# In the in-projection of a hybrid encoder layer, GpSimd adds the squares of each chunk ahead of a single matmul with ones

## The chip, the cores and the metric

The kernel runs as one program on one core of one Trainium2 chip. A core has five engines with queues of their own: TensorE (PE, with its weight loads shown apart as PEld), VectorE (DVE), ScalarE (ACT), GpSimd (POOL) and SyncE (SP, which here only starts DMA transfers). They meet through semaphores. The metric is the device time of one execution in microseconds (us). The kernel before took 2768.72 us as the median of three runs, 2767.32 to 2776.0.

## The reference

One layer of a streaming encoder is computed for 1024 prompt positions and 8 x 16 sample positions, 1152 positions in all, each with 1024 features:

```python
def rmsnorm(x, g):
    xf = x.astype(jnp.float32)
    y = xf * lax.rsqrt(jnp.mean(xf * xf, axis=-1, keepdims=True) + RMS_EPS)
    return (y * g.astype(jnp.float32)).astype(x.dtype)
...
xn = rmsnorm(x, norm_mix[l])
lru_x, lru_y, swa_p, rw, gl = jnp.split(xn @ w_in[l], IN_SPLITS, axis=-1)
...
x = x + merged @ w_out[l]
x = x + cross_attn(rmsnorm(x, norm_x[l]), mk, mv, w_xq[l], w_xo[l])
f, ffn_buf = conv_ffn(rmsnorm(x, norm_ffn[l]), w_up[l], ffn_conv_w[l], w_down[l], ffn_buf)
```

Only the first of these norms is touched: for each position the sum over 1024 features of the squares of x, which scales every column of `x @ w_in`. The part of that projection at hand feeds an RG-LRU branch (a causal convolution, two gates and a linear recurrence) and the token shift of an RWKV-7 branch.

## The kernel before

Activations lie with features on the partitions: x is 8 blocks (KD) of 128 features by 1152 positions (T), and the positions are cut into 3 chunks of 384 (TC). Each float32 operand is split into a rounded part (`hi`) and a rest (`lo`), and a product is made of three matmuls: hi by hi, lo by hi, hi by lo. ScalarE makes the hi part and VectorE the lo part, of the weights (`split_hi` L157, `split_lo` L163) as of x (`round_x` L463, `rest_of_x` L549).

The projection is not normalised before the matmuls. The unscaled x goes in, and the scale by position is applied as VectorE empties each PSUM bank (`empty` L567). The scale comes in four steps: ScalarE squares the 8 blocks of a chunk into a ring of 4 buffers (`squares` L468); TensorE multiplies each by a matrix of ones, so that every partition holds the sum (`sums` L690, 8 matmuls that accumulate in the bank SUMS); ScalarE takes the root (`root` L475); VectorE inverts it (`inverse` L555).

Every engine's order is written out over the same count of *slots*. A slot is half a unit on TensorE, a unit being one tile of 128 output features by one chunk: 24 matmuls, 12 in each half (`Units.half` L170). The first two tiles go chunk by chunk, since x arrives chunk by chunk: slots 0 and 1 are tile 0 on chunk 0, slots 2 and 3 tile 1 on chunk 0, slots 4 to 7 the same on chunk 1, 8 to 11 on chunk 2. From slot 12 on each tile has its three chunks in six slots (12 to 17 tile 2, 18 to 23 tile 3, and so on). The first matmul of a unit waits for its tile's lo weights, and for one of four banks to be emptied; up to slot 11 each block of a chunk also waits for its lo part. At three slots the gate matmuls of the recurrence (`lru_gates` L698) are put in; the first come behind slot 21 and wait for VectorE's `convolve` (L626).

Weights arrive through one raw buffer, so the load of tile 3 starts when the lo part of tile 2 is made. A tile's hi part waits for TensorE to be done with the tile two before it. Three tables give the slot at which VectorE empties a unit (`EMPTIED_AT`), shifts and mixes a feature tile (`RW_AT`, `shifted` L595) and begins a tile of the recurrence (`LX_AT`).

## Time and profile before

| | |
|---|---|
| median of three runs | 2768.72 us |
| the profiled execution | 2771.12 us |
| its span, first to last instruction | 2769.3 us |
| TensorE (matmuls) busy | 2556.8 us, 92% |
| VectorE busy | 1554.0 us, 56% |
| ScalarE busy | 964.6 us, 35% |
| GpSimd busy | 307.1 us, 11% |

The span is one execution as the hardware profiler saw it; 1.8 us lie around it. The busy times are sums over the whole span, while the change touches its first 80 us or so: what counts there is what each engine waits for. Times in the rows below are from the start of the span. A duration runs to the end of the instruction, and the next one on the same engine can start a little before it.

### The profile page before, as it was taken

The page shows a single profiled execution, that of the slowest core. Times are in us where ns is not written, and L with a number is a line of the kernel's source. Part 1 is how long each engine was busy: PE and PEld are TensorE (multiplying, and loading weights), DVE is VectorE, ACT ScalarE, POOL GpSimd, SP SyncE. Part 2 cuts the span into 40 slices and gives each one's busy share as a digit, 9 for nine tenths or more (in the row PEclk, how much of TensorE's full clock was granted, in tenths as well). Part 3 has the DMA queues.
Part 4 walks back from the last instruction along what each step waited for, and adds up shares of the span by engine and source line. Part 5 has one row for each costly group of instructions (what it writes and reads, how often), then busy time and mean ns, then how long its engine had stood idle before and what let it go on. Part 6 is the DMA issues. An engine that isn't in the chain of part 4 may idle for free. (4 is left out here: it accounts for less than half of the span.)

```text
span 2769.3 us, 48761 instructions
## 1 busy us (share of the span) xinstructions
PE 2556.8 (92%) x20214; PEld 2399.9 (87%) x20214; DVE 1554.0 (56%) x2419; ACT 964.6 (35%) x1498; POOL 307.1 (11%) x587
## 2 busy tenths in 40 slices
PE   8999798686999999995899996899999999999997
PEld 7999766475899999993899995789999899999997
DVE  5665356667344544444665422558854788368863
ACT  5332056322123222222313301345433544345542
POOL 0111123300000000000001200011111211123320
PEclk9999899798999999997999998999999999999999
DMA  4222345554322223222765326643344433443343
GB/s 152 65 65 82 121 171 208 170 155 128 119 82 88 75 88 115 70 79 76 241 204 180 109 87 219 191 153 130 125 139 153 140 126 125 147 164 130 127 126 97
DMA packets 225100, 361.43 MB, mean 131 GB/s; under 512 B 46368, under 2 KB 163488, under 8 KB 224096
## 3 DMA queue, kind: packets, MB, share of 16 engines
q1 hardware_dynamic: 212496, 333.92, 37.7%
q0 software_dynamic: 6144, 21.24, 2.1%
q8 instruction: 161, 2.64, 0.4%
q10 hardware_dynamic: 6240, 3.15, 0.4%
q14 instruction: 59, 0.48, 0.1%
HBM read 275.77 MB, written 83.38 MB: 130 GB/s over the span
## 5 line engine op out<-in xcount | busy, mean ns | idle before, releaser
L2065 PE MATMUL ffn_bank<-ffn_shared_x_hi,ffn_shared_w_hi 128*128 128x384 f32 x1248 | 421.5, 338 | 16.5 <-DVE ffn_shared_w_lo L2055 7.1
L2065 PE MATMUL ffn_bank<-ffn_shared_x_lo,ffn_shared_w_hi 128*128 128x384 f32 x1248 | 419.0, 336 | 0.0
L2065 PE MATMUL ffn_bank<-ffn_shared_x_hi,ffn_shared_w_lo 128*128 128x384 f32 x1248 | 418.8, 336 | 0.0
L2048 ACT CAST ffn_shared_w_hi<-ffn_shared_w_raw 128x1024 fp32r<-128x1024 f32 (+1 forms) x228 | 234.6, 1030 | 428.3 <-PE ffn_bank L2065 385.5
L2065 PE MATMUL mix_bank<-mix_operand,mix_w_hi 128*128 128x384 f32 x1344 | 346.5, 337 | 30.8 <-DVE mix_operand L2245 29.8
L2055 DVE TENSOR_TENSOR ffn_shared_w_lo<-ffn_shared_w_raw,ffn_shared_w_hi 128x1024 fp32r<-128x1024 f32 (+1 forms) x228 | 272.8, 1197 | 173.9 <-ACT ffn_shared_w_hi L2048 173.9
L2065 PEld LDWEIGHTS mix_bank<-mix_operand,mix_w_hi 128*128 128x128 f32 x1344 | 244.3, 189 | 34.6 <-DVE mix_w_lo L2055 22.6
L2065 PEld LDWEIGHTS ffn_bank<-ffn_shared_x_hi,ffn_shared_w_hi 128*128 128x128 f32 x1248 | 236.1, 189 | 19.5 <-issue 13.5
L2065 PEld LDWEIGHTS ffn_bank<-ffn_shared_x_hi,ffn_shared_w_lo 128*128 128x128 f32 x1248 | 235.9, 189 | 0.8 <-issue 0.3
L2065 PEld LDWEIGHTS ffn_bank<-ffn_shared_x_lo,ffn_shared_w_hi 128*128 128x128 f32 x1248 | 235.7, 189 | 0.0
L2065 PE MATMUL mix_bank<-mix_operand,mix_w_lo 128*128 128x384 f32 x672 | 225.4, 335 | 0.0
L185 PE MATMUL delta_dense<-x_hi,win_win_hi 128*128 128x384 f32 x576 | 215.6, 374 | 9.8 <-PEq L109 6.0
L185 PE MATMUL delta_dense<-x_lo,win_win_hi 128*128 128x384 f32 x576 | 196.6, 341 | 0.0
L185 PE MATMUL delta_dense<-x_hi,win_win_lo 128*128 128x384 f32 x576 | 196.6, 341 | 0.0
L185 PE MATMUL inproj_dense<-x_hi,win_win_hi 128*128 128x384 f32 x528 | 181.5, 344 | 9.6 <-DVE x_lo L552 9.5
L185 PE MATMUL inproj_dense<-x_hi,win_win_lo 128*128 128x384 f32 x528 | 179.2, 339 | 0.0
L185 PE MATMUL inproj_dense<-x_lo,win_win_hi 128*128 128x384 f32 x528 | 179.2, 339 | 0.0
L2065 PE MATMUL ffn_bank<-ffn_h_lo,ffn_shared_w_hi 128*128 128x384 f32 x528 | 176.4, 334 | 0.0
L2065 PE MATMUL ffn_bank<-ffn_h_hi,ffn_shared_w_hi 128*128 128x384 f32 x528 | 176.4, 334 | 0.0
L2065 PE MATMUL ffn_bank<-ffn_h_hi,ffn_shared_w_lo 128*128 128x384 f32 x528 | 176.4, 334 | 0.0
L185 PEld LDWEIGHTS delta_dense<-x_hi,win_win_hi 128*128 128x128 f32 x576 | 109.5, 190 | 23.1 <-issue 15.5
L2065 PEld LDWEIGHTS mix_bank<-mix_operand,mix_w_lo 128*128 128x128 f32 x672 | 127.0, 189 | 0.4
(366 smaller groups left out, 4768.2 us busy)
## 6 DMA issues: line engine op xcount, KB each, us to landing
ffn_shared_w_raw<-in_w_up SPq DMA_DIRECT2D x132, 512.0 KB, 3.4
win_win_raw<-in_w_in SPq DMA_DIRECT2D x52, 512.0 KB, 4.0
ffn_shared_w_raw<-in_w_down SPq DMA_DIRECT2D x48, 512.0 KB, 3.5
scratch_gates<-delta_gates SPq DMA_DIRECT2D x72, 192.0 KB, 4.2
mix_pieces<-scratch_gates SPq DMA_DIRECT2D x72, 192.0 KB, 3.2
ffn_shared_w_raw<-in_w_xo SPq DMA_DIRECT2D x24, 512.0 KB, 3.5
scratch_features<-prepare_a_r_b_k POOLq DMA_DIRECT2D x12, 768.0 KB, 4.3
ffn_shared_w_raw<-in_w_down SPq DMA_DIRECT2D x24, 384.0 KB, 3.1
```

The costliest lines, as they stand in the source:

```text
L185: mm = pe.matmul(self.bank(u, banks), w[j % 2][:, k, :], x[:, k, col:col + n], start=(k == 0 and i == 0), stop=(k == KD - 1 and i == 2), s ...
L2048: act.copy(self.hi[j % self.splits][:, 0:kt], self.raw[j % self.raws][:, 0:kt]).then_inc(self.rounded, 1)
L2055: dve.tensor_tensor(self.lo[s][:, 0:kt], self.raw[j % self.raws][:, 0:kt], self.hi[s][:, 0:kt].bitcast(F32), ALU.subtract).then_inc(self.r ...
L2065: mm = pe.matmul(bank, w[s][:, k, :], x, start=(start and k == 0 and i == 0), stop=(stop and k == kt - 1 and i == 2), skip_group_check=True)
```

## The change

GpSimd gets 21 additions, 7 for each chunk, which add the eight squares into one of two new buffers (`add_squares`). TensorE then does one matmul with ones for each chunk in place of eight. ScalarE's squares wait for GpSimd's additions in place of TensorE's matmuls before they reuse a buffer of the ring. The sums move from behind slots 1, 5 and 9 to behind slots 5, 9 and 13; the inverses from slots 3, 7 and 11 to 6, 10 and 14; the first six emptied banks from slots 4, 8 and 12 to 6, 10 and 14; the shift of feature tiles 0 and 1 from slot 12 to 14; and the last root from ahead of ScalarE's slot loop to slot 11.

```diff
--- before.py
+++ after.py
@@ -362,6 +362,8 @@
         prompt, samples = (lambda x: x[:, 0:SEQ]), (lambda x: x[:, SEQ:T].rearrange("p (b s) -> p b s", b=NB))
         padded = xp[:, 3 + SEQ:PAD].rearrange("p (b s) -> p b s", b=NB)
         sq = [sb(f"square{i}", [P, TC]) for i in range(4)]
+        square_sum = [sb(f"square_sum{i}", [P, TC]) for i in range(2)]
+        added = lambda n: (KD - 1) * (n // KD) + max(n % KD, 1)
         ZP = 1 + SEQ + NB * (1 + NS)
         z = [sb(f"z{s}", [P, ZP]) for s in range(2)]
         diff, out = [sb(f"difference{s}", [P, ZP - 1]) for s in range(2)], [sb(f"mixed{s}", [P, T]) for s in range(2)]
@@ -373,8 +375,8 @@
         lx = [j for j, (kind, _) in enumerate(kinds) if kind == "lx"]
         ly_tiles = [j for j, (kind, _) in enumerate(kinds) if kind == "ly"]
         END = dense.last[len(kinds) - 1] + 1
-        RW_AT = {f: max(dense.last[rw[f]] + 1, 12) for f in range(NRW)}
-        EMPTIED_AT = {0: 4, 1: 4, 2: 8, 3: 8, 4: 12, 5: 12} | {u: s + 1 for s, (u, second) in dense.half_at.items() if second and 12 <= s + 1 <= END and u >= 6}
+        RW_AT = {f: max(dense.last[rw[f]] + 1, 14) for f in range(NRW)}
+        EMPTIED_AT = {0: 6, 1: 6, 2: 10, 3: 10, 4: 14, 5: 14} | {u: s + 1 for s, (u, second) in dense.half_at.items() if second and 12 <= s + 1 <= END and u >= 6}
         LX_AT = {f: dense.last[lx[f]] + 1 for f in range(KM)}
         at = lambda times, slot: [f for f in sorted(times) if times[f] == slot]
         with nc.Block() as block:
@@ -436,6 +438,19 @@
                 pool.memset(env["eps"][:, 1:2], GN_EPS).then_inc(S("eps_set"), 1)
                 for s in range(2):
                     pool.memset(z[s][:, 0:1], 0.0).then_inc(S("padding_zero"), 1)
+                def add_squares(c):
+                    total = square_sum[c % 2]
+                    if c >= 2:
+                        pool.wait_ge(S("summed"), c - 1)
+                    for k in range(1, KD):
+                        n = c * KD + k
+                        pool.wait_ge(S("squares"), n + 1)
+                        if k > 1:
+                            pool.wait_ge(S("added"), added(n - 1))
+                        first = sq[(n - 1) % 4] if k == 1 else total
+                        pool.tensor_tensor(total[:], first[:], sq[n % 4][:], ALU.add).then_inc(S("added"), 1)
+                for c in range(NTC):
+                    add_squares(c)
                 pool.wait_ge(S("shift_in"), 16)
                 for slot in range(END + 12):
                     for f in at(RW_AT, slot + 5):
@@ -469,11 +484,11 @@
                     for k in range(KD):
                         n = c * KD + k
                         if n >= 4:
-                            act.wait_ge(S("summed"), n - 3)
+                            act.wait_ge(S("added"), added(n - 4))
                         act.activation(sq[n % 4][:], xt[:, k, cols(c)], ACT.Square).then_inc(S("squares"), 1)
 
                 def root(c):
-                    act.wait_ge(S("summed"), KD * (c + 1))
+                    act.wait_ge(S("summed"), c + 1)
                     act.activation(rs[:, cols(c)], SUMS[:, 0:TC], ACT.Sqrt, scale=1.0 / D, bias=env["eps"][:, 0:1]).then_inc(S("roots"), 1)
 
                 def rates_first():
@@ -519,10 +534,11 @@
                     else:
                         root(c - 1)
                     squares(c)
-                root(NTC - 1)
                 for slot in range(END + 9):
                     if slot in dense.hi_at and slot < END:
                         dense.split_hi(act, dense.hi_at[slot])
+                    if slot == 11:
+                        root(NTC - 1)
                     if slot == LX_AT[0] - 6:
                         rates_first()
                     if slot == LX_AT[0] - 3:
@@ -664,8 +680,8 @@
                 for slot in range(END + 9):
                     if slot in (3, 7):
                         rest_of_x((slot + 1) // 4)
-                    if slot in (3, 7, 11):
-                        inverse(slot // 4)
+                    if slot in (6, 10, 14):
+                        inverse(slot // 4 - 1)
                     for u in at(EMPTIED_AT, slot):
                         empty(u)
                     for f in at(RW_AT, slot):
@@ -688,12 +704,10 @@
                 operands = {"x": (xh, xl)}
 
                 def sums(c):
-                    for k in range(KD):
-                        n = c * KD + k
-                        pe.wait_ge(S("squares"), n + 1)
-                        if c and k == 0:
-                            pe.wait_ge(S("roots"), c)
-                        pe.matmul(SUMS[:, 0:TC], env["mask"]("ones"), sq[n % 4][:], start=(k == 0), stop=(k == KD - 1)).then_inc(S("summed"), 1)
+                    pe.wait_ge(S("added"), (KD - 1) * (c + 1))
+                    if c:
+                        pe.wait_ge(S("roots"), c)
+                    pe.matmul(SUMS[:, 0:TC], env["mask"]("ones"), square_sum[c % 2][:], start=True, stop=True).then_inc(S("summed"), 1)
 
                 def lru_gates(f):
                     pe.wait_ge(S("gate_w_in"), 16)
@@ -708,10 +722,10 @@
                     x_ready = (lambda c, k: pe.wait_ge(S("x_split"), c * KD + k + 1)) if slot < 12 else None
                     if slot < END:
                         dense.half(pe, slot, operands, banks, x_ready)
-                    if slot in (1, 5, 9):
-                        if slot == 1:
+                    if slot in (5, 9, 13):
+                        if slot == 5:
                             pe.wait_ge(S("masks_in"), 16)
-                        sums(slot // 4)
+                        sums(slot // 4 - 1)
                     for f in at(LX_AT, slot - 3):
                         lru_gates(f)
```

On TensorE, where the sums of the first chunk stood and stand: the matmuls that write `inproj_square_sums` are the ones in question, those of L185 the projection's.

```order
 L185 MATMUL inproj_dense<-x_hi,win_win_lo 128x384
 L185 MATMUL inproj_dense<-x_lo,win_win_hi 128x384
-L696 MATMUL inproj_square_sums<-inproj_square,masks 128x384 [waits inproj_squares,inproj_masks_in]
-L696 MATMUL inproj_square_sums<-inproj_square,masks 128x384 [waits inproj_squares] x7
 L185 MATMUL inproj_dense<-x_hi,win_win_hi 128x384 [waits inproj_x_split,win_win_w_rest]
 L185 MATMUL inproj_dense<-x_hi,win_win_lo 128x384
@@ -74,6 +72,5 @@
 L185 MATMUL inproj_dense<-x_hi,win_win_lo 128x384
 L185 MATMUL inproj_dense<-x_lo,win_win_hi 128x384
-L696 MATMUL inproj_square_sums<-inproj_square,masks 128x384 [waits inproj_roots,inproj_squares]
-L696 MATMUL inproj_square_sums<-inproj_square,masks 128x384 [waits inproj_squares] x7
+L710 MATMUL inproj_square_sums<-inproj_square_sum,masks 128x384 [waits inproj_added,inproj_masks_in]
```

The eight matmuls behind slot 1 are gone, and one stands behind slot 5, where the eight of the second chunk were.

On VectorE, from the second chunk's inverse (RECIPROCAL) to the third tile's weights, before. `win_win_lo` is a tile's lo weights, `inproj_difference` and `inproj_mixed` belong to `shifted`, `inproj_softplus` is the first small step of the recurrence's rates.

```order
L557 RECIPROCAL x_rs<-x_rs 128x384 [waits inproj_roots]
L565 TENSOR_TENSOR inproj_z<-inproj_dense,x_rs 128x384 [waits inproj_inverse_roots,win_win_unit_ready] x2
L557 RECIPROCAL x_rs<-x_rs 128x384 [waits inproj_roots]
L165 TENSOR_TENSOR win_win_lo<-win_win_raw,win_win_hi 128x1024 [waits win_win_w_rounded]
L565 TENSOR_TENSOR inproj_z<-inproj_dense,x_rs 128x256 [waits inproj_inverse_roots,win_win_unit_ready]
L565 TENSOR_TENSOR inproj_z<-inproj_dense,x_rs 128x8x16
L565 TENSOR_TENSOR inproj_z<-inproj_dense,x_rs 128x256 [waits inproj_inverse_roots,win_win_unit_ready]
L565 TENSOR_TENSOR inproj_z<-inproj_dense,x_rs 128x8x16
L599 TENSOR_TENSOR inproj_difference<-inproj_z 128x1160 [waits inproj_shift_put0,win_win_unit_used]
L603 SCALAR_TENSOR_TENSOR inproj_mixed<-inproj_difference,vec,inproj_z 128x1024 [waits inproj_difference0]
L605 SCALAR_TENSOR_TENSOR inproj_mixed<-inproj_difference,vec,inproj_z 128x128
L599 TENSOR_TENSOR inproj_difference<-inproj_z 128x1160 [waits inproj_shift_put1,win_win_unit_used]
```

And from the same inverse on in the changed kernel:

```order
L573 RECIPROCAL x_rs<-x_rs 128x384 [waits inproj_roots]
L581 TENSOR_TENSOR inproj_z<-inproj_dense,x_rs 128x384 [waits inproj_inverse_roots,win_win_unit_ready] x2
L165 TENSOR_TENSOR win_win_lo<-win_win_raw,win_win_hi 128x1024 [waits win_win_w_rounded]
L626 TENSOR_SCALAR inproj_softplus<-inproj_softplus 128x4 [waits inproj_e]
L573 RECIPROCAL x_rs<-x_rs 128x384 [waits inproj_roots]
L581 TENSOR_TENSOR inproj_z<-inproj_dense,x_rs 128x256 [waits inproj_inverse_roots,win_win_unit_ready]
L581 TENSOR_TENSOR inproj_z<-inproj_dense,x_rs 128x8x16
L581 TENSOR_TENSOR inproj_z<-inproj_dense,x_rs 128x256 [waits inproj_inverse_roots,win_win_unit_ready]
L581 TENSOR_TENSOR inproj_z<-inproj_dense,x_rs 128x8x16
L581 TENSOR_TENSOR inproj_xt<-inproj_dense,x_rs 128x384 [waits inproj_squares,inproj_x_split,inproj_inverse_roots,win_win_unit_ready]
L615 TENSOR_TENSOR inproj_difference<-inproj_z 128x1160 [waits inproj_shift_put0,win_win_unit_used]
L619 SCALAR_TENSOR_TENSOR inproj_mixed<-inproj_difference,vec,inproj_z 128x1024 [waits inproj_difference0]
```

The lo weights of the third tile come ahead of the last inverse now, and the small step that waits for `inproj_e` (ScalarE's exponential of the rates) too; the emptied banks and the shift come behind both.

On ScalarE, from the first root on, before:

```order
L477 ACT_TABLE_LOAD
L477 ACTIVATE x_rs<-inproj_square_sums,eps 128x384 [waits inproj_summed]
L473 ACTIVATE inproj_square<-inproj_xt 128x384 [waits inproj_summed] x8
L466 ACTIVATE x_hi<-inproj_xt,vec 128x384 [waits inproj_x_in2_0]
L466 ACTIVATE x_hi<-inproj_xt,vec 128x384 x3
L466 ACTIVATE x_hi<-inproj_xt,vec 128x384 [waits inproj_x_in2_1]
L466 ACTIVATE x_hi<-inproj_xt,vec 128x384 x3
L477 ACTIVATE x_rs<-inproj_square_sums,eps 128x384 [waits inproj_summed]
L473 ACTIVATE inproj_square<-inproj_xt 128x384 [waits inproj_summed] x8
L477 ACTIVATE x_rs<-inproj_square_sums,eps 128x384 [waits inproj_summed]
L161 CAST win_win_hi<-win_win_raw 128x1024 [waits win_win_unit_ready,win_win_w_arrived]
L480 ACTIVATE inproj_softplus<-vec 128x4
```

And in the changed kernel:

```order
L492 ACT_TABLE_LOAD
L492 ACTIVATE x_rs<-inproj_square_sums,eps 128x384 [waits inproj_summed]
L488 ACTIVATE inproj_square<-inproj_xt 128x384 [waits inproj_added] x8
L481 ACTIVATE x_hi<-inproj_xt,vec 128x384 [waits inproj_x_in2_0]
L481 ACTIVATE x_hi<-inproj_xt,vec 128x384 x3
L481 ACTIVATE x_hi<-inproj_xt,vec 128x384 [waits inproj_x_in2_1]
L481 ACTIVATE x_hi<-inproj_xt,vec 128x384 x3
L492 ACTIVATE x_rs<-inproj_square_sums,eps 128x384 [waits inproj_summed]
L488 ACTIVATE inproj_square<-inproj_xt 128x384 [waits inproj_added] x8
L161 CAST win_win_hi<-win_win_raw 128x1024 [waits win_win_unit_ready,win_win_w_arrived]
L492 ACTIVATE x_rs<-inproj_square_sums,eps 128x384 [waits inproj_summed]
L495 ACTIVATE inproj_softplus<-vec 128x4
```

The squares wait for the additions, and the hi part of the third tile (CAST) comes ahead of the last root.

## Rows read from the trace of the kernel before

**Rows 1.** A stretch: length; busy PE, PEld, DVE, ACT, POOL; granted clock; DMA.

```profile
56.00:68.70 12.70, 12.66 (x72) 12.66 (x73) 10.34 (x23) 2.54 (x3) 3.02 (x6) 1.00 0.56 178
```

**Rows 2.** What TensorE waited for in the first 340 us: total, times, longest.

```profile
PE inproj_dense L185 <- DVE x_lo L552: 9.5, 1, 9.5
PE inproj_square_sums L696 <- ACT inproj_square L473: 3.1, 1, 3.1
```

**Rows 3.** TensorE in order of time: start, duration, instruction, [idle before].

```profile
19.09 5.40 PE L696 MATMUL inproj_square_sums<-inproj_square,masks 128*128 128x384 f32 x16 [3.12 <-ACT inproj_square L473]
24.04 0.63 PE L185 MATMUL inproj_dense<-x_hi,win_win_hi 128*128 128x384 f32 x1
...
56.04 0.44 PE L185 MATMUL inproj_dense<-x_hi,win_win_hi 128*128 128x384 f32 x1
...
77.21 4.62 PE L706 MATMUL inproj_gate<-inproj_xt,inproj_gate_w 128*128 128x384 f32 x12
```

**Rows 4.** ScalarE in order of time.

```profile
18.43 4.04 ACT L473 ACTIVATE inproj_square<-inproj_xt 128x384 f32<-128x384 f32 x8
22.38 4.15 ACT L466 ACTIVATE x_hi<-inproj_xt,vec 128x384 fp32r<-128x384 f32 x8
...
28.32 1.75 ACT L473 ACTIVATE inproj_square<-inproj_xt 128x384 f32<-128x384 f32 x4
...
51.74 0.58 ACT L477 ACTIVATE x_rs<-inproj_square_sums,eps 128x384 f32<-128x384 f32 x1 [2.06 <-PE inproj_square_sums L696]
52.23 1.04 ACT L161 CAST win_win_hi<-win_win_raw 128x1024 fp32r<-128x1024 f32 x1
...
53.38 1.28 ACT L482 ACT_TABLE_LOAD   x1
```

**Rows 5.** VectorE in order of time.

```profile
18.56 1.22 DVE L165 TENSOR_TENSOR win_win_lo<-win_win_raw,win_win_hi 128x1024 fp32r<-128x1024 f32 x1 [5.53 <-ACT win_win_hi L161]
23.01 4.33 DVE L552 SCALAR_TENSOR_TENSOR x_lo<-inproj_xt,vec,x_hi 128x384 fp32r<-128x384 f32 x8 [3.23 <-ACT x_hi L466]
...
52.36 2.55 DVE L557 RECIPROCAL x_rs<-x_rs 128x384 f32<-128x384 f32 x1 [7.82 <-ACT x_rs L477]
54.83 1.16 DVE L165 TENSOR_TENSOR win_win_lo<-win_win_raw,win_win_hi 128x1024 fp32r<-128x1024 f32 x1
...
63.22 1.22 DVE L165 TENSOR_TENSOR win_win_lo<-win_win_raw,win_win_hi 128x1024 fp32r<-128x1024 f32 x1
...
69.65 0.81 DVE L634 TENSOR_SCALAR inproj_xt<-inproj_xt,vec 128x1024 f32<-128x1024 f32 x1
...
75.50 0.35 DVE L637 SCALAR_TENSOR_TENSOR inproj_xt<-inproj_xt,vec 128x128 f32<-128x128 f32 x1
```

**Rows 6.** GpSimd's additions of this shape in later stages: ns, least/median/most.

```profile
L2191 POOL TENSOR_TENSOR mix_pieces<-mix_pieces x21: 1012/1019/1134, 1493.7 to 1577.3; 128x384 f32<-128x384 f32 x21
```

**Rows 7.** GpSimd and VectorE side by side in the FFN stage.

```profile
1829.08 1.13 POOL L2810 TENSOR_TENSOR ffn_sum<-ffn_sum,ffn_square 128x384 f32<-128x384 f32 x1 [2.56 <-ACT ffn_square L2835]
...
1823.07 0.60 DVE L2928 SCALAR_TENSOR_TENSOR ffn_shared_x_lo<-ffn_xt,vec,ffn_shared_x_hi 128x384 fp32r<-128x384 f32 x1
...
1829.25 1.37 DVE L2928 SCALAR_TENSOR_TENSOR ffn_shared_x_lo<-ffn_xt,vec,ffn_shared_x_hi 128x384 fp32r<-128x384 f32 x1
```

**Rows 8.** Stretches around two idle times of TensorE, columns as in rows 1.

```profile
2467.20:2470.70 3.50, 0.01 (x1) 0.04 (x1) 1.38 (x2) 2.46 (x5) 0.00 (x0) 1.00 0.69 276
...
2471.60:2475.00 3.40, 3.40 (x13) 3.40 (x12) 3.40 (x6) 2.60 (x6) 2.01 (x3) 0.50 0.38 151
2149.00:2152.60 3.60, 0.02 (x1) 0.05 (x1) 1.39 (x2) 2.47 (x5) 0.00 (x0) 1.00 0.71 272
2152.60:2156.00 3.40, 3.40 (x20) 3.40 (x21) 3.40 (x5) 2.61 (x6) 2.30 (x2) 1.00 0.49 154
```

**Rows 9.** GpSimd and its releaser around its first addition of the run.

```profile
1493.68 1.01 POOL L2191 TENSOR_TENSOR mix_pieces<-mix_pieces 128x384 f32<-128x384 f32 x1 [3.13 <-ACT mix_pieces L2215]
...
1493.08 0.51 ACT L2215 ACTIVATE mix_pieces<-mix_pieces 128x384 f32<-128x384 f32 x1
```

## The prediction, made before the changed kernel ran

> **What bounds the kernel now.** I read the busy times first: TensorE does nearly all of the span, so a change pays only by what it does to TensorE's order of work. Then what TensorE waited for: in the first 340 us only twice, 9.5 us for the first operands and 3.1 us for the first squares [rows 2]. The matmuls with ones show up after that second wait: 16 passes (two for each float32 matmul) from 19.09 to 24.04, 4.95 us, 0.31 a pass [rows 3]. Three chunks make 14.9 us of TensorE's time, and the rest of this stage runs without a gap at full clock: 72 matmuls in 12.7 us, 0.176 us each, 2.11 us a slot [rows 1]. So the change takes away 14.9 + 3.1 us at most and pays back 3 x 0.62 us. Whether any of it is kept depends on what else is late by then, read from ScalarE and VectorE [rows 4, 5].
>
> **The sum, followed through the new order.** Times are from the span's start; a hand-over between engines is taken as 0.05 us.
>
> *Chunk 0.* With no sums behind slot 1, slot 2 waits for tile 1's lo weights, made at 18.56 + 1.22 = 19.8 [rows 5]. Slots 2 and 3 end at 24.0, where they began before [rows 3]: 4.2 us gained. TensorE now stands idle from 16.0 to 19.8.
>
> The squares are the next limit. A free square comes every 0.41 us (four in 1.75 us [rows 4]); an addition takes 1.02 us on GpSimd where this shape appears [rows 6], so 1.06 with its wait on the one before. Square 7 reuses the buffer of square 3 and waits for the third addition. The first addition starts about 19.7, the third ends at 22.8, and ScalarE gets to `x_hi` of chunk 1 at 23.25 (before: 22.38 [rows 4]).
>
> The additions left over, four to seven, run beside VectorE's `x_lo` of chunk 1. The trace has that meeting: an `x_lo` of the FFN stage takes 0.60 us alone and 1.37 us when a GpSimd addition runs, and that addition takes 1.13 us in place of 1.02 [rows 7, 6]. They take turns rather than share. So three `x_lo` take 0.53 + 1.0 us each and five 0.53 (eight in 4.33 us [rows 5]): 7.2 us, from 23.9 to 31.1, where it was 27.3. The Trainium skill has this as a rule: in "GPSIMD Engine Reference", section Specifications, GpSimd's SBUF interfaces are shared with VectorE and contended by VectorE instructions with two SBUF inputs. `x_lo` and the lo weights have two; without turns the sum below would come out 6 us lower, with them it stands.
>
> TensorE takes a block 0.53 us after its `x_lo`: slots 4 and 5 run 25.5 to 31.7 in place of 4.2 us. The one sum ends at 32.3, and root 0 (its table is loaded ahead of the wait) at 32.9.
>
> *Chunk 1.* The squares of chunk 1 stand behind root 0 on ScalarE, and root 0 now behind slot 5. Two squares by 33.85, third addition by 37.0, `x_hi` from 37.45, first `x_lo` done at 38.6 (one turn lost), the eighth at 45.35. Slots 6 and 7 end at 36.5, TensorE waits 3.1 us, slots 8 and 9 end at 45.9, the sum at 46.5, root 1 at 47.15.
>
> *Chunk 2.* Squares again: third addition 51.2, last square 51.65, hi weights of tile 2 52.7 (1.04 us [rows 4]), lo weights 1.16 us [rows 5] plus half a turn: 54.4. Slots 10 and 11 end at 50.7, so TensorE waits 3.7 us and starts slot 12 at 54.4. Before it did so at 56.04 [rows 3]. Of 16.2 us taken away, 1.6 are left here.
>
> *The last root.* Its sum ends at 54.4 + 4.2 + 0.6 = 59.2, the root at 59.8; before, the root began at 51.74 [rows 4]. VectorE's inverse cannot start then: ahead of it stands the small step that waits for ScalarE's exponential, which comes behind the root with 0.2 for the Abs, a table load of 1.28 [rows 4] and 0.2: 61.7. Before, from the start of the inverse (52.36) to the lo weights of tile 3 (63.22) were 10.86 us [rows 5], of which 1.1 (tile 2's lo weights) now lie ahead. So the lo weights of tile 3 start at 61.7 + 9.8 = 71.5 and are there at 72.7, in place of 64.4. TensorE: slots 14 and 15 to 63.4, 1.6 us for the bank of unit 4 (inverse, then its copies: 65.0), slots 16 and 17 to 69.2, then 3.5 us for those weights: slot 18 at 72.8. Before: 56.04 + 12.66 = 68.7 [rows 3, 1]. Four us lost.
>
> *To the first gates.* VectorE still has one emptied bank, the rates and another bank (2.9 us), then the convolution (69.65 to 75.8, 6.2 us [rows 5]): 81.8. TensorE's slots 18 to 21 end at 81.2. The gates start at 81.9 in place of 77.21 [rows 3]: **4.7 us later**. Behind them TensorE again has all it needs, as in [rows 1], and the shift stays to the end. GpSimd's hand-over may be longer than 0.05; I take 5.
>
> **TensorE's clock.** The new order leaves idle times of 3.8, 1.5 and two of 1.0, 3.1 and two of 1.0, 3.7 and 3.5 us. In the trace an idle time of 3.5 us is followed by a stretch of 3.4 us at 1.2 GHz, clock 0.50; after 3.6 us elsewhere it stayed at 2.4 GHz, and so it did after the 3.1 us in front of the first sums [rows 8, 3]. At 1.2 GHz the x13 of that stretch stand against x20 at full clock, so a fall costs 1.2 to 1.5 us. The first is hidden by the wait for chunk 1. The four behind lie on the chain, since each next root waits for TensorE; all four make 5.5 us (0.5 of the last is hidden by the convolution), a repeated one more. I take three: 4 us.
>
> **Sum.** 5 + 4 = 9 us on the profiled execution's 2771.1 (span 2769.3 and 1.8 around it), 2780. That execution lies 2.4 above the median of the runs, so for a median: 2768.7 + 9 = **2778 us**. Bounds of the unknown: no fall of the clock 2774; every fall, some twice, +7, 2781; an addition at 1.13 us (the FFN's [rows 7]) adds 0.1 x 3 for each of three chunks and its turns, 1 to 2 us more.
>
> **Costs taken as nothing.** GpSimd's copies of the shift states now stand behind all 21 additions, about 57 us; `shifted` needs them at 66. SyncE's loads keep their order; the stores of the mixed tiles now stand behind the load of tile 4, whose wait ends with the lo weights of tile 3; the buffers are wanted again 40 us on.
>
> **Rivals.**
> 1. *Same chain, the clock holds* (or falls once): +4 to +7, 2775. For it: 3.1 and 3.6 us without a fall. Against: three of the idle times are 3.5 us or longer, and two have more gaps right behind. Chance 0.27.
> 2. *The removed passes are kept*: faster. Place: slots 4 to 12. If GpSimd's additions and VectorE do not take turns, the x_lo of chunks 1 and 2 come 3 us earlier each and slot 12 starts at 48 in place of 56; price -8 there, of which the last root's detour on VectorE takes back all but 1 to 3, so 2766 to 2768. For the full 13 us, 2756, the tables would have to leave VectorE early as well. It decides at the first `x_lo` of chunk 1: at 0.6 us this is the case. Against: [rows 7]. No loss or a small gain: 0.08; faster by over 0.3%: 0.04.
> 3. *GpSimd is much slower than its rows*, 1.3 us and more for an addition that waits for its forerunner, against 1.02 [rows 6]: each chunk's squares end a us later and each turn costs 0.3 more, three times, +5: 2783. Chance 0.07.
> 4. *The first addition is held up.* Its place is 19.7 us. GpSimd's first addition of the run starts 0.09 us behind its square and takes 1.01 [rows 9], so nothing is held up there; if 6 us were, chunk 1 would slip by them, 2784. Chance 0.03. The Trainium skill, "GPSIMD Engine Reference", section Instruction dispatch, has the first call of a freshly loaded library cost about 6 us unseen.
>
> **How the numbers follow.** The forecast's chance is 0.51. A measurement of this kernel can tell about 0.3%, 8.3 us, from no change: 2777. The forecast (2775.5 to 2782 by itself) lies above that with 0.42 of its 0.51, rivals 3 and 4 add 0.10: slower 0.52. Same: 0.09 + 0.27 + 0.08 = 0.44. Faster 0.04. The range 2770 to 2785 leaves out most of rival 2 and the tail of 3 and 4.
>
> **What would show it.** Right: `x_lo` of chunks 1 and 2 with the first three at about 1.5 us; roots 0 and 1 starting near 32 and 47; TensorE idle for 3 to 4 us ahead of slots 2, 8, 12 and 18; slot 12 at 54 to 57; the gates at 82 to 87; clock below 1.00 in the first 80 us. Wrong: gates at or before 77, `x_lo` at 0.6 throughout, or a stage that ends late by something else than that shift.

## The result, and the profile after

| | before | after |
|---|---|---|
| median, beside each other on one chip | 2771.35 us (20 runs) | 2779.1 us (20 runs) |
| lowest and highest | 2767.32 to 2781.97 | 2771.0 to 2785.97 |
| profiled span | 2769.3 us | 2768.9 us |
| TensorE (matmuls) busy | 2556.8 us | 2547.0 us |
| GpSimd busy | 307.1 us | 328.7 us |

The ratio of the times is 1.0025, 95% interval 1.0016 to 1.0035: the changed kernel is 6.9 us slower (4.4 to 9.7); the two medians lie 7.8 apart. TensorE is busy 9.8 us less, and the kernel takes longer. The profiled execution of the changed kernel happens to be the fastest of its twenty; its span says nothing of the difference, and the readings here are of the first 90 us.

What TensorE waited for in the first 340 us (total, times, longest), in answer to [rows 2]:

```profile
PE inproj_dense L185 <- DVE x_lo L568: 13.4, 6, 9.4
PE inproj_dense L185 <- DVE win_win_lo L165: 11.6, 3, 4.2
PE inproj_dense L185 <- DVE inproj_z L581: 1.5, 1, 1.5
```

The wait for the first squares (3.1 us) is gone. Five short waits for `x_lo` have joined the one for the first operands (4.0 us in all), three waits for lo weights (11.6) and one for an emptied bank (1.5): 17.1 us of new waits for 3.1 of old, against some 13 us of passes taken away.

TensorE of the changed kernel in order of time, in answer to [rows 3]:

```profile
19.54 0.64 PE L185 MATMUL inproj_dense<-x_hi,win_win_hi 128*128 128x384 f32 x1 [4.15 <-DVE win_win_lo L165]
...
38.57 0.41 PE L185 MATMUL inproj_dense<-x_hi,win_win_hi 128*128 128x384 f32 x1 [2.48 <-DVE x_lo L568]
...
56.26 0.44 PE L185 MATMUL inproj_dense<-x_hi,win_win_hi 128*128 128x384 f32 x1 [4.09 <-DVE win_win_lo L165]
...
62.12 0.81 PE L710 MATMUL inproj_square_sums<-inproj_square_sum,masks 128*128 128x384 f32 x2
...
76.44 0.45 PE L185 MATMUL inproj_dense<-x_hi,win_win_hi 128*128 128x384 f32 x1 [3.31 <-DVE win_win_lo L165]
...
86.54 4.62 PE L720 MATMUL inproj_gate<-inproj_xt,inproj_gate_w 128*128 128x384 f32 x12
```

Read the brackets: slot 2 waits 4.15 us and starts at 19.54, where it began at 24.04. Slot 8 (38.57) and slot 12 (56.26) wait again, and slot 12 is 0.2 us behind the kernel before: all that was gained is gone. Slot 18 waits at 76.44, which did not wait before, and the gates start at 86.54 in place of 77.21.

VectorE, in answer to [rows 5], and ScalarE, in answer to [rows 4]:

```profile
23.75 6.61 DVE L568 SCALAR_TENSOR_TENSOR x_lo<-inproj_xt,vec,x_hi 128x384 fp32r<-128x384 f32 x8 [4.26 <-ACT x_hi L481]
...
37.80 6.58 DVE L568 SCALAR_TENSOR_TENSOR x_lo<-inproj_xt,vec,x_hi 128x384 fp32r<-128x384 f32 x8 [1.61 <-ACT x_hi L481]
...
54.37 1.84 DVE L165 TENSOR_TENSOR win_win_lo<-win_win_raw,win_win_hi 128x1024 fp32r<-128x1024 f32 x1 [2.10 <-ACT win_win_hi L161]
...
65.19 0.17 DVE L626 TENSOR_SCALAR inproj_softplus<-inproj_softplus 128x4 f32<-128x4 f32 x1 [8.98 <-ACT inproj_softplus L497]
65.27 2.55 DVE L573 RECIPROCAL x_rs<-x_rs 128x384 f32<-128x384 f32 x1
...
75.17 1.22 DVE L165 TENSOR_TENSOR win_win_lo<-win_win_raw,win_win_hi 128x1024 fp32r<-128x1024 f32 x1
```

```profile
20.38 0.94 ACT L488 ACTIVATE inproj_square<-inproj_xt 128x384 f32<-128x384 f32 x2 [0.49 <-POOL inproj_square_sum L451]
...
31.90 0.58 ACT L492 ACTIVATE x_rs<-inproj_square_sums,eps 128x384 f32<-128x384 f32 x1 [3.34 <-PE inproj_square_sums L710]
...
47.98 0.58 ACT L492 ACTIVATE x_rs<-inproj_square_sums,eps 128x384 f32<-128x384 f32 x1 [6.66 <-PE inproj_square_sums L710]
...
53.31 1.03 ACT L161 CAST win_win_hi<-win_win_raw 128x1024 fp32r<-128x1024 f32 x1
...
62.97 0.58 ACT L492 ACTIVATE x_rs<-inproj_square_sums,eps 128x384 f32<-128x384 f32 x1 [8.63 <-PE inproj_square_sums L710]
...
63.66 1.28 ACT L497 ACT_TABLE_LOAD   x1
```

Eight `x_lo` take 6.6 us in place of 4.33; the first two of chunk 1, each by itself:

```profile
23.75 0.62 DVE L568 SCALAR_TENSOR_TENSOR x_lo<-inproj_xt,vec,x_hi 128x384 fp32r<-128x384 f32 x1 [4.26 <-ACT x_hi L481]
...
24.29 1.38 DVE L568 SCALAR_TENSOR_TENSOR x_lo<-inproj_xt,vec,x_hi 128x384 fp32r<-128x384 f32 x1
```

The first is short, and the second, third and fourth are long (1.38, 1.37, 1.36), in chunk 2 as well. The squares wait for additions ([... <-POOL]) where four came in 1.75 us. The last root starts at 62.97 in place of 51.74, and the inverse behind it at 65.27 in place of 52.36: the small step at 65.19 stands ahead of it and waits for ScalarE's exponential behind the table load at 63.66. Everything that VectorE does from there to the lo weights of tile 3 (75.17, before 63.22) comes 12 us later.

GpSimd's additions of the first chunk in order of time, then all 18 that wait for their forerunner (least, median and most ns) and the 16 `x_lo` of chunks 1 and 2:

```profile
19.15 1.21 POOL L451 TENSOR_TENSOR inproj_square_sum<-inproj_square 128x384 f32<-128x384 f32 x1 [18.21 <-ACT inproj_square L488]
20.50 7.33 POOL L451 TENSOR_TENSOR inproj_square_sum<-inproj_square_sum,inproj_square 128x384 f32<-128x384 f32 x6
```

```profile
L451 POOL TENSOR_TENSOR inproj_square_sum<-inproj_square_sum,inproj_square x18: 992/1010/1802, 20.5 to 57.2; 128x384 f32<-128x384 f32 x18
...
L568 DVE SCALAR_TENSOR_TENSOR x_lo<-inproj_xt,vec,x_hi x16: 604/612/1380, 23.7 to 43.8; 128x384 fp32r<-128x384 f32 x16
```

Where VectorE is out of its way an addition takes 1.01 us, and in the time order the next one starts 1.15 us after it (0.14 of hand-over). Beside `x_lo` additions took 1.13 to 1.30 us, and one beside the lo weights of tile 2 took 1.80. `x_lo` has two sizes, 0.61 alone and 1.38 beside an addition, as in [rows 7].

TensorE's clock, columns as in [rows 1]:

```profile
40.10:46.90 6.80, 6.60 (x20) 5.64 (x19) 4.29 (x6) 1.21 (x3) 1.61 (x2) 0.50 0.00 0
...
56.00:68.70 12.70, 10.89 (x51) 10.34 (x51) 3.61 (x6) 4.59 (x7) 2.46 (x6) 0.87 0.18 42
```

From 40.1 to 46.9 the granted clock is 0.50, the level of 1.2 GHz. The second row is the stretch of [rows 1]: 51 matmuls where there were 72, at a mean clock of 0.87. In the first 90 us the trace has four stretches at the lower level (19.6 to 23.0, 40.1 to 46.9, 57.2 to 60.6, 77.6 to 81.1), behind idle times of 2.5 to 4.2 us. The first profile of the kernel before has none there.

### The profile page after: what moved, and what is told of

Its sections match the earlier page's. It is cut to its first block and busy times, and to the rows that moved or that the text cites. A ratio compares the mean times of both kernels' runs of the same rounds, so it can differ in the third digit from the quotient of the medians.

```text
span 2768.9 us, 48717 instructions
## 1 busy us (share of the span) xinstructions
PE 2547.0 (92%) x20172; PEld 2393.2 (86%) x20172; DVE 1558.8 (56%) x2419; ACT 964.4 (35%) x1498; POOL 328.7 (12%) x608
## 5 line engine op out<-in xcount | busy, mean ns | idle before, releaser
L2079 PEld LDWEIGHTS ffn_bank<-ffn_shared_x_hi,ffn_shared_w_hi 128*128 128x128 f32 x1248 | 235.5, 189 | 18.2 <-issue 12.1
L185 PE MATMUL delta_dense<-x_hi,win_win_hi 128*128 128x384 f32 x576 | 215.5, 374 | 9.7 <-PEq L109 6.0
L185 PE MATMUL inproj_dense<-x_hi,win_win_hi 128*128 128x384 f32 x528 | 185.6, 351 | 26.5 <-DVE x_lo L568 13.4
L185 PE MATMUL delta_dense<-x_lo,win_win_hi 128*128 128x384 f32 x576 | 196.2, 341 | 0.0
L185 PE MATMUL delta_dense<-x_hi,win_win_lo 128*128 128x384 f32 x576 | 196.1, 340 | 0.0
L185 PE MATMUL inproj_dense<-x_hi,win_win_lo 128*128 128x384 f32 x528 | 182.1, 345 | 0.0
L185 PE MATMUL inproj_dense<-x_lo,win_win_hi 128*128 128x384 f32 x528 | 181.9, 344 | 0.0
L185 PEld LDWEIGHTS delta_dense<-x_hi,win_win_hi 128*128 128x128 f32 x576 | 109.2, 190 | 23.0 <-issue 15.4
L185 PEld LDWEIGHTS inproj_dense<-x_hi,win_win_hi 128*128 128x128 f32 x528 | 101.9, 193 | 31.1 <-DVE win_win_lo L165 21.9
```

The costliest lines, as they stand in the source:

```text
L185: mm = pe.matmul(self.bank(u, banks), w[j % 2][:, k, :], x[:, k, col:col + n], start=(k == 0 and i == 0), stop=(k == KD - 1 and i == 2), s ...
L2079: mm = pe.matmul(bank, w[s][:, k, :], x, start=(start and k == 0 and i == 0), stop=(stop and k == kt - 1 and i == 2), skip_group_check=True)
```

## One yardstick for the experiments

Single executions of this kernel differ by more than the effects looked for, so I read two things of each run: the ratio over all executions, and from the one profile the time from the start of tile 1's lo weights on VectorE (18.56 in [rows 5], 18.26 in the changed kernel) to the first gates. The first point is taken because the weights land up to 1.3 us earlier or later from one execution to the next, whatever the kernel. "Against before" is the difference to 59.9, the mean of four profiles of the kernel before (58.65, 60.41, 60.42, 60.09). The last column is the ratio's distance from 1 times 2771.

| kernel | lo weights to gates | against before | ratio, interval | in us |
|---|---|---|---|---|
| the changed kernel, two profiles | 68.3, 66.9 | +7.7 | 1.0025, 1.0016 to 1.0035 | +6.9 |
| e2, three additions | 63.4 | +3.5 | 1.0003, 0.9991 to 1.0015 | +0.8 |
| e3, last root early | 62.6 | +2.7 | 1.0001, 0.9987 to 1.0014 | +0.3 |
| e4, idle filled | 63.7 | +3.8 | 1.0014, 1.0001 to 1.0026 | +3.9 |
| e5, moved only | 72.0 | +12.1 | 1.0039, 1.0024 to 1.0054 | +10.8 |
| e6, one-pass sums | 52.5 | -7.4 | 0.9972, 0.9960 to 0.9983 | -7.8 |
| e7, one-pass, later | 49.5 | -10.4 | 0.9964, 0.9950 to 0.9979 | -10.0 |
| e8, ring of eight | 63.1 | +3.2 | 1.0007, 0.9995 to 1.0020 | +1.9 |
| e9, both repairs | 58.9 | -1.0 | 0.9999, 0.9985 to 1.0013 | -0.3 |

In all nine rows the gates' shift lies within the interval of the whole ratio, though these intervals are some 5 to 8 us wide. The profiles say it more sharply: from the first gates to the last matmul of the in-projection it is 250.0 us in all four profiles of the kernel before and in both of the changed one (250.0 or 250.1 in the eight others), so nothing of the shift is caught up there. The next stage's first matmul waits 15 to 17 us for a load and, counted the same way, starts 6.7 us later in the changed kernel on the means. The experiments have one profile each, and profiles of one kernel lie up to 1.8 us apart here, so smaller differences of this column say nothing. Five forecasts of the gates' time missed, each by less than 1 us: e2 (82.84 for 79 to 82), e3 (81.04 for 82 to 83), e4 (82.28 for 83 to 84), e5 (90.69 for 86 to 90) and e9 (58.9 after the lo weights for 59.5 to 61).

## The experiments

**e2: only three additions.** From the changed kernel; GpSimd stops after square 3, and TensorE's matmul waits for all squares. The squares of blocks 4 to 7 are left out of the sum, so the result is not the norm's. ScalarE's squares still wait for the first three additions, but no addition runs beside `x_lo` or the lo weights of tile 2.

```diff
...
-                    for k in range(1, KD):
+                    for k in range(1, 4):
...
```

> Theory: 9 us are lost in the first 90 us (first gate matmul at 86.5 us in place of 77.2), and part of it by GpSimd's additions 4 to 7 of a chunk, which take turns with VectorE's x_lo (6.6 us for eight in place of 4.3). Here GpSimd makes only the first three additions of a chunk, so the squares of blocks 4 to 7 are left out of the sum. The x_lo of chunks 1 and 2 take 4.3 us, roots 0 and 1 start about 2.5 and 4 us earlier than in the changed kernel (31.9, 48.0), the first gates at 79 to 82, the whole about 5 us less than the changed kernel. Rival, the moved sums and roots alone cost the time: x_lo shorten but the gates stay at 85 or later. Rival, the additions are all of it: gates at 77 or before.

ScalarE's fifth and sixth square, and VectorE's `x_lo` of chunks 1 and 2:

```profile
21.61 0.94 ACT L488 ACTIVATE inproj_square<-inproj_xt 128x384 f32<-128x384 f32 x2 [0.49 <-POOL inproj_square_sum L451]
```

```profile
24.98 4.33 DVE L568 SCALAR_TENSOR_TENSOR x_lo<-inproj_xt,vec,x_hi 128x384 fp32r<-128x384 f32 x8 [4.26 <-ACT x_hi L481]
37.61 4.32 DVE L568 SCALAR_TENSOR_TENSOR x_lo<-inproj_xt,vec,x_hi 128x384 fp32r<-128x384 f32 x8 [1.61 <-ACT x_hi L481]
```

Both are 4.33 us again, as in [rows 5] (6.6 in the changed kernel), and the gates come 4.3 us earlier than the changed kernel's. The lo weights of tile 2 take 1.23 us in place of 1.84. The squares keep the changed kernel's pace: the wait of 0.49 us is the one above, and `x_lo` of chunk 1 starts 5.49 us after tile 1's lo weights in both. So the 4.3 us are what the last four additions cost, beside VectorE's work and in front of the sum, and not the squares' pace; that is e8's. The four falls of the clock are still there, so it is not those additions that bring them.

**e3: the last root early.** From the changed kernel; the third sum goes behind slot 12 in place of 13, and VectorE's small step that waits for the exponential goes behind the inverse.

```diff
-                    if slot == LX_AT[0] - 5:
+                    if slot == LX_AT[0] - 3:
                         rates_first()
...
-                    if slot in (5, 9, 13):
+                    if slot in (5, 9, 12):
...
-                        sums(slot // 4 - 1)
+                        sums(2 if slot == 12 else slot // 4 - 1)
```

> The changed kernel with its last sum behind slot 12 in place of 13, and VectorE's small step of the rates two slots later, so that the last inverse no longer waits for ScalarE's table load and exponential. Theory: the last inverse starts 4 us earlier (65.3 before: 2.1 us a slot and 2.0 us the detour), and since VectorE works from there to the convolution without a gap, the first gates start at 82 to 83 in place of 86.5; total 4 us less than the changed kernel. Rival, TensorE's clock and the turns set the time: under 1 us gained.

The last inverse and the lo weights of tile 3:

```profile
60.77 2.55 DVE L573 RECIPROCAL x_rs<-x_rs 128x384 f32<-128x384 f32 x1 [5.20 <-ACT x_rs L492]
...
70.68 1.22 DVE L165 TENSOR_TENSOR win_win_lo<-win_win_raw,win_win_hi 128x1024 fp32r<-128x1024 f32 x1
```

The inverse starts at 60.77 in place of 65.27, and the lo weights of tile 3 at 70.68 in place of 75.17: the same 4.5 us. TensorE's wait at slot 18 falls from 3.3 to 1.3 us and the clock behind it stays up; two falls are left (38.4 and 55.5). Against the changed kernel 5.0 us are won, for three lines changed. They are two moves, and ScalarE's row of the last root tells them apart:

```profile
60.15 0.58 ACT L492 ACTIVATE x_rs<-inproj_square_sums,eps 128x384 f32<-128x384 f32 x1 [6.46 <-PE inproj_square_sums L710]
```

The root starts 2.8 us earlier (62.97 before), which is the sum's place. The inverse starts 0.62 us after the root in place of 2.30, which is the way over the table load: 1.7 us. So the late last root is one cause by itself, and the table load is the smaller part of it. Neither move was run alone.

**e4: idle times filled.** From the changed kernel; 12 matmuls whose result nobody reads, into a spare bank, behind slots 1, 7, 11 and 17.

```diff
+        spare = bank("spare")
...
+                    if slot in (1, 7, 11, 17):
+                        for i in range(12):
+                            pe.matmul(spare[:, 0:TC], xh[:, i % 8, 0:P], xh[:, i % 8, 0:TC], start=True, stop=True, skip_group_check=True)
```

> The changed kernel with 12 matmuls of no use (2.1 us, into the eighth PSUM bank) put behind slots 1, 7, 11 and 17, where TensorE idles 4.2, 2.5, 4.1 and 3.3 us. Theory: the four falls to 1.2 GHz in the first 82 us go or become fewer; slots 12 and 13 take 4.2 us in place of 5.9, the first gates start at 83 to 84 in place of 86.5, the total is 3 us less than the changed kernel. Rival, the falls are hidden behind VectorE: the clock holds and the gates stay at 86 or later. If TensorE's clock does not depend on its idle time, the falls stay.

TensorE, and the stretch that answers to the changed kernel's 40.1 to 46.9:

```profile
54.61 0.44 PE L185 MATMUL inproj_dense<-x_hi,win_win_hi 128*128 128x384 f32 x1 [2.06 <-DVE win_win_lo L165]
58.94 0.81 PE L711 MATMUL inproj_square_sums<-inproj_square_sum,masks 128*128 128x384 f32 x2
...
82.28 4.70 PE L721 MATMUL inproj_gate<-inproj_xt,inproj_gate_w 128*128 128x384 f32 x12 [0.30 <-DVE inproj_xt L654]
```

```profile
39.00:47.00 8.00, 6.58 (x32) 5.15 (x33) 5.85 (x8) 3.38 (x8) 2.93 (x3) 1.00 0.00 0
```

One fall is left (19.8 to 23.2), which the wait for chunk 1 hides. The order of work is the changed kernel's, so this is its chain without the price of the clock: slot 12 at 54.61, gates at 82.28. The prediction had 54.4 and 81.9. The clock's price is the rest, 67.6 - 63.7 = 3.9 us on the mean of the two profiles, 4.6 and 3.3 by itself; the prediction had 4. The ratios over all executions do not tell e4 from the changed kernel.

**e5: moved only.** From the kernel before: sums, roots, inverses and emptied banks at the changed kernel's places, the eight matmuls with ones kept, nothing on GpSimd, eight buffers for squares.

```diff
...
-                    if slot in (1, 5, 9):
+                    if slot in (5, 9, 13):
...
```

> The moves alone: eight matmuls with ones a chunk as before, but behind slots 5, 9 and 13 and with everything else where the changed kernel has it; the ring has 8 squares, GpSimd adds nothing. Theory (squares of the next chunk stand behind a root that stands behind slot 5): no turns, so x_lo take 4.3 us, but each sum takes 5.0 us in place of 0.6 on the chain; the first gates start at 86 to 90, so the moves alone lose 9 us and more. Rival, the additions are what costs: gates at 77 to 80, the total within 3 us of before.

The first sums on TensorE, and VectorE's `x_lo` and first inverse:

```profile
30.07 5.32 PE L698 MATMUL inproj_square_sums<-inproj_square,masks 128*128 128x384 f32 x16
```

```profile
22.54 4.33 DVE L554 SCALAR_TENSOR_TENSOR x_lo<-inproj_xt,vec,x_hi 128x384 fp32r<-128x384 f32 x8 [2.60 <-ACT x_hi L467]
...
36.04 2.55 DVE L559 RECIPROCAL x_rs<-x_rs 128x384 f32<-128x384 f32 x1 [9.18 <-ACT x_rs L478]
```

The move by itself costs 12.1 us at the gates (two falls of the clock in it, at 20.5 and 78.5). With it in place, the change as it stands is 4.4 us better (72.0 to 67.6), but that step holds two things: GpSimd gets the additions, and the ring goes from eight buffers to four. e8 has the additions with eight buffers, and from e5 to e8 it is 8.9 us (72.0 to 63.1). So the change holds a gain of some 9 us, a loss of 12 by the later places, and one of 4.5 because the squares wait for additions in a ring of four. VectorE is done with `x_lo` at 26.9 and then idles 9.2 us, until the inverse at 36.04.

**b_again, a_again, b_third, b_fourth: the two kernels once more.** No edit.

> The kernel before, a second profiled execution, to see whether its first 100 us repeat. Theory (the gates' shift is real and stays): no fall of TensorE's clock after its 3.1 us idle time in front of the first sums, gates at 77 to 78, as in the first profile. Rival (part of the +9.3 us at the gates is luck of one execution, which would explain why e2_three_additions, e3_last_root_early and e4_idle_filled moved the gates by 5.6, 3.8 and 5.1 us but the median by 2 us or less to 4): the clock falls behind that idle time in this execution, and the gates come at 78.5 to 80.

> The changed kernel, a second profiled execution. Theory: the in-projection repeats within 0.5 us (first x_lo of chunk 1 about 23.8, eight x_lo 6.6 us, four falls of the clock, gates at 86 to 87), since it is a chain of waits; what differs is whether the 9 us are kept to the end, and here 5 to 9 of them should be. Rival: the falls come at random, one to three of four, gates at 83 to 85.

> The kernel before, a third profiled execution, to see how often its 3.1 to 3.6 us idle time in front of the first sums is followed by a fall of the clock (once in two so far: gates at 77.2 without, 79.4 with). Theory (it is a near thing and goes both ways): gates at 77 to 80, by the fall; the two ways differ by 2.2 us there. Rival (the first profile was the rule): no fall, 77.2.

> The kernel before, a fourth profiled execution, for the same question. Theory: a fall in about half of the executions. Rival: none but the one seen.

The kernel before in its second profile, and the stretch behind its wait:

```profile
19.55 7.09 PE L696 MATMUL inproj_square_sums<-inproj_square,masks 128*128 128x384 f32 x16 [3.62 <-ACT inproj_square L473]
...
79.42 4.63 PE L706 MATMUL inproj_gate<-inproj_xt,inproj_gate_w 128*128 128x384 f32 x12
```

```profile
20.90:24.30 3.40, 3.40 (x7) 1.82 (x6) 0.00 (x0) 1.75 (x5) 0.33 (x2) 0.50 0.75 291
```

The first 16 passes take 7.09 us in place of 5.40 [rows 3], at clock 0.50. The third and fourth profiles show the same (gates at 78.83 and 78.78). The idle times were 3.6, 3.7 and 2.8 us, and 3.1 in the one that stayed at 2.4 GHz, so the idle time's length alone doesn't decide. "The first profile was the rule" is refuted: it was the exception of four, 1.2 us better than their mean. The changed kernel's second profile has four falls again and the gates at 85.64, 0.9 us earlier than the first and outside the half microsecond I had allowed.

**e6: one-pass sums.** From the kernel before; squares and ones are written as fp32r, which TensorE multiplies in one pass (x8 below for eight matmuls, x16 in float32). Each square loses its low bits by it. Nothing else is moved.

```diff
-        sq = [sb(f"square{i}", [P, TC]) for i in range(4)]
+        sq = [sb(f"square{i}", [P, TC], F32R) for i in range(4)]
+        ones_r = sb("ones_r", [P, P], F32R)
...
```

> The kernel before with squares and ones in the one-pass form of float32, eight sums per chunk still on TensorE at slots 1, 5 and 9; nothing on GpSimd, nothing else moved (the sum of squares loses the low bits of each square). Theory: the time of those matmuls is kept to the last microsecond when nothing else is moved late, so each costs about 0.18 in place of 0.62 us; ScalarE's squares come every 0.41 us and now pace them, so 2.0 us are saved at the first sums and up to 3.5 at the second and third: gates at 70 to 72 in place of 77.2, time 5 to 7 us less, ratio 0.9975 to 0.998. Rival (time taken from TensorE here comes back at another wait: lo weights, x_lo, the emptied banks): gates at 75 or later and ratio within 0.001 of 1.

```profile
19.92 3.48 PE L699 MATMUL inproj_square_sums<-inproj_square,inproj_ones_r 128*128 128x384 f32 x8 [3.08 <-ACT inproj_square L474]
...
32.86 2.64 PE L699 MATMUL inproj_square_sums<-inproj_square,inproj_ones_r 128*128 128x384 f32 x8
...
71.92 4.62 PE L709 MATMUL inproj_gate<-inproj_xt,inproj_gate_w 128*128 128x384 f32 x12
```

The sums of chunks 1 and 2 take 2.64 us in place of 5.32, paced by the squares, those of chunk 0 3.48 in place of 5.40: 7.3 us less in all. The gates come 7.4 us earlier than the mean of the kernel before, and 6.1 earlier than its first profile, which has no fall of the clock where e6 has one (19.0 to 25.9). TensorE has no new wait up to the gates, so of the time taken away here all but the fall is kept. That removed time can be kept in this place is what rival 2 said; in the change the later places prevented it (e5).

**e7: one pass, eight buffers, sums behind slots 3, 6 and 9.** From the kernel before, with e6's form of the squares. The cut shows the places of the sums alone.

```diff
...
-                    if slot in (1, 5, 9):
+                    if slot in (3, 6, 9):
...
```

> As e6_one_pass_sums, with eight buffers for squares in place of four and the sums behind slots 3, 6 and 9, so that squares never wait for TensorE and no sum waits for a square. Theory: TensorE waits about 3.8 us for tile 1's lo weights in front of slot 2 (as the changed kernel did, with one fall of the clock behind it), x_lo of chunks 1 and 2 come earlier by 1 to 3 us, gates at 67 to 70, time 7 to 9 us less than before. Rival: the roots come a slot or two later than in e6_one_pass_sums and VectorE's inverse with them, so the gates are no earlier than there, 70 to 72.

```profile
20.44 0.69 PE L185 MATMUL inproj_dense<-x_hi,win_win_hi 128*128 128x384 f32 x1 [4.79 <-DVE win_win_lo L165]
...
33.89 1.55 PE L699 MATMUL inproj_square_sums<-inproj_square,inproj_ones_r 128*128 128x384 f32 x8
...
68.67 4.62 PE L709 MATMUL inproj_gate<-inproj_xt,inproj_gate_w 128*128 128x384 f32 x12
```

Eight sums now take 1.55 us. Slot 2 waits 4.79 us as in the changed kernel, and yet this is the fastest of all at 0.9964 (0.9950 to 0.9979), 10 us under the kernel before. Its gates are 3.0 us earlier than e6's, but the two ratios' intervals overlap, so that it beats e6 is shown for the first gates only. Both beat both kernels.

**e8: a ring of eight squares.** From the changed kernel.

```diff
-        sq = [sb(f"square{i}", [P, TC]) for i in range(4)]
+        sq = [sb(f"square{i}", [P, TC]) for i in range(8)]
...
-                        if n >= 4:
-                            act.wait_ge(S("added"), added(n - 4))
-                        act.activation(sq[n % 4][:], xt[:, k, cols(c)], ACT.Square).then_inc(S("squares"), 1)
+                        if n >= 8:
+                            act.wait_ge(S("added"), added(n - 8))
+                        act.activation(sq[n % 8][:], xt[:, k, cols(c)], ACT.Square).then_inc(S("squares"), 1)
```

> The changed kernel with eight buffers for squares in place of four: ScalarE never waits for an addition, x_hi starts 0.7 to 1.2 us earlier in each chunk. Theory (GpSimd's seven additions and VectorE's x_lo take turns, so what ScalarE gains in front is paid by one more turn): x_lo of chunk 1 starts about 23.0, four in place of three of the eight take 1.3 us or more, all eight 7.3 us in place of 6.6, end within 0.3 us of 30.4 as in the changed kernel; lo weights of tile 2 take longer than 1.84 us; gates 0 to 1 us earlier than the changed kernel's, ratio to before 1.002 to 1.003. Rival (the ring of four is what the change loses by): x_lo in 6.6 us again and everything 1 us earlier in each chunk, gates 3 us earlier, ratio 1.001.

VectorE, and TensorE at slot 12 and the gates:

```profile
23.35 7.73 DVE L568 SCALAR_TENSOR_TENSOR x_lo<-inproj_xt,vec,x_hi 128x384 fp32r<-128x384 f32 x8 [2.60 <-ACT x_hi L481]
...
37.05 7.51 DVE L568 SCALAR_TENSOR_TENSOR x_lo<-inproj_xt,vec,x_hi 128x384 fp32r<-128x384 f32 x8
...
52.47 1.23 DVE L165 TENSOR_TENSOR win_win_lo<-win_win_raw,win_win_hi 128x1024 fp32r<-128x1024 f32 x1 [0.56 <-ACT win_win_hi L161]
```

```profile
53.75 0.44 PE L185 MATMUL inproj_dense<-x_hi,win_win_hi 128*128 128x384 f32 x1 [1.95 <-DVE win_win_lo L165]
...
82.59 4.62 PE L720 MATMUL inproj_gate<-inproj_xt,inproj_gate_w 128*128 128x384 f32 x12
```

Both theories are half right. The turns came as the theory said: one more addition beside `x_lo` and part of another, 7.7 and 7.5 us in place of 6.6, so chunk 1 gains only 0.5 us of the squares' earlier end. The gain is the rival's and more: 4.5 us at the gates, where it had 3. What the theory missed is chunk 2: its squares have no `x_lo` beside them, ScalarE casts tile 2's hi weights at 51.40 in place of 53.31, and the lo weights take 1.23 us in place of 1.84, because here VectorE got in first and an addition waited (the longest of this chunk took 1.92 us, the others 1.0). Slot 12 waits 1.95 in place of 4.09 and no fall follows, so part of the 4.5 us is the clock.

**e9: both repairs, e8 and e3.**

> The changed kernel with both repairs, the ring of eight squares (e8_ring_of_eight) and the last sum behind slot 12 with VectorE's small step moved behind the inverse (e3_last_root_early). Each alone brought the gates 4 to 5 us earlier, counted from tile 1's lo weights (68.3 and 67.0 us in the changed kernel, 63.1 and 62.6 with one repair). Theory (two separate terms, the squares' pace and the last root's way over ScalarE's table load; they overlap only in the clock, where either removes a fall): 59.5 to 61 us after those lo weights, the same as the kernel before (58.7 to 60.4), ratio 0.999 to 1.001. Rival (both stand on the same wait, slot 18's lo weights, so the second repair finds it gone): 62 to 63 us and ratio 1.0005 to 1.001 again.

```profile
51.12 0.44 PE L185 MATMUL inproj_dense<-x_hi,win_win_hi 128*128 128x384 f32 x1 [1.96 <-DVE win_win_lo L165]
...
77.25 4.70 PE L720 MATMUL inproj_gate<-inproj_xt,inproj_gate_w 128*128 128x384 f32 x12 [0.39 <-DVE inproj_xt L653]
```

The two nearly add up, 8.8 us where they won 4.5 and 5.0 alone: 58.9 us, within the four profiles of the kernel before (58.7 to 60.4), ratio 0.9999 (0.9985 to 1.0013). So the squares' pace and the late last root are two separate causes, and with both gone no loss is left that these runs can see. No gain is either, with 13 us of passes taken off TensorE. Two falls of the clock (21.0 and 51.7) and the turns of GpSimd and VectorE, which e2 prices, are still in this kernel; it was not run without them.

## Why the prediction was right

It said 2778 us, slower; measured were 2779.1 and a loss of 6.9 us (4.4 to 9.7), where its sum had 9. A loss of 6.9 us is itself less than the 8.3 that the prediction called distinguishable; the twenty runs of each told it apart all the same. That 2778 and 2779.1 lie so close is partly luck: the kernel before had a median of 2771.35 in these runs and not 2768.7, 2.6 us more, and the loss was 1 to 2 us less than the sum.

**The chain, 5 us: shown.** e4 is that chain without the clock, and its later points stand within half a microsecond: slot 12 (54.4 forecast, 54.61), last inverse (61.7, 62.09), slot 18 (72.8, 73.26), gates (81.9, 82.28). Between them two errors cancel, which is luck: the turns were taken too dear, so `x_lo` of chunk 2 ends at 44.8 and not 45.35, and the additions and tile 2's lo weights too cheap (1.15 us for 1.06, 1.84 for 1.66). The detour behind the table load was taken as 1.9 us and costs 1.7. The chain's other part, that the roots come late because of their new places, is e5 and e3. Two slips of the working touch no sum: the first `x_lo` of chunk 2 "done at 38.6 (one turn lost)" should be 39.6, which its wait of 3.1 us uses, and the list of idle times leaves out the 1.6 us for the bank of unit 4 (measured 1.55).

**Turns of GpSimd and VectorE: mechanism right, price too high.** Forecast were 7.2 us for eight `x_lo`; measured 6.61 and 6.58, and 4.33 without additions (e2, e5). The three turns cost 2.3 us, 0.76 each, in place of 1.0, and they fall on the second to fourth `x_lo`, not on the first three. The additions follow each other at 1.15 us in place of 1.06. The step that was mis-sized is "three `x_lo` take 0.53 + 1.0 us each": they take 1.29 each. The Trainium skill, "GPSIMD Engine Reference", section Specifications, has GpSimd's SBUF interfaces shared with VectorE and contended by VectorE instructions with two SBUF inputs. The trace agrees: `x_lo` has two such inputs and takes 1.38 us beside an addition, 0.62 without.

**The clock, 4 us: right in sum.** The forecast had the first fall hidden by the wait for chunk 1 and took three of the four places behind it. The trace has that first fall (19.6) and three more, at slots 8, 12 and 18; in front of slot 4, where only 0.4 to 0.5 us of idle came together, there was none. The second profile has the same four places. Against e4 they cost 3.9 us by the two profiles' mean. The single falls did not each cost the 1.2 to 1.5 us of the forecast. At slot 8 the idle time was 2.5 us and not 3.1, and still the clock fell: for 6.8 us in the first profile, which made the next sum 2.0 us late, and for 3.4 us in the second, which cost nothing there (sum at 45.51, in e4 at 45.45). Behind slot 12 the fall cost 1.5 and 2.3 us, behind slot 18 1.1.

**The base: missed.** The prediction read "so it did after the 3.1 us in front of the first sums" as what the kernel before does. It is what one execution in four did. The mean of four pays 1.2 us more than the one that the sum stood on, and a loss is counted from that mean: 5 + 4 - 1.2 = 7.8, against 7.7 at the gates and 6.9 in the end. At the gates this is nearly the whole of the sum's excess. In the whole time it cannot be shown, since 4.4 to 9.7 holds 9 as well.

**The rivals.** Rival 1 (the clock holds) fell with the four stretches at 0.50. Rival 2 (the passes are kept) fell, but its sign was badly chosen: "at the first `x_lo` of chunk 1: at 0.6 us this is the case". That one took 0.62 us, since the addition beside it started 0.2 us later (23.95); the turns show from the second on. e6 and e7 show where the rival would have held. Rival 3: an addition that waits for its forerunner took 1.01 us in the median, not 1.3; only single ones beside VectorE's work took 1.3 and 1.8. Rival 4: the first addition starts at 19.15, within 0.1 us of the second square's end (18.14 + 0.41 + 0.5), and takes 1.21, 0.19 us more than its like, beside tile 1's lo weights on VectorE (18.26 to 19.49). Nothing of 6 us is to be seen there. The rule of the Trainium skill on a freshly loaded library ("GPSIMD Engine Reference", section Instruction dispatch) is seen in no run here.

## What to carry to other kernels

Work taken off the busiest engine is kept only as far as nothing that it waits for is moved later to make room. Here the moves cost 12 us; the removed work was worth 9 with eight buffers for squares and 4 with four. Before handing work to another engine, look whether the same engine can do it in fewer passes where it stands: that was worth 8 to 10 us, at the price of the squares' low bits. And profile the kernel before more than once when the effect is a few microseconds, since a base read from one execution can lack a stall that most of them have.
